# Norm vectors as 28 rows of 256 floats, spread over the partitions by TensorE, in place of nine broadcast loads

## What was changed

The host lays all norm vectors out as 28 rows of 256 floats, in the order norm_mix_g, norm_ffn_g, ln_g with ln_b for layer 0, the same for layer 1, then final_norm_g. One DMA on ScalarE's queue brings them into 28 partitions. To spread a vector, TensorE multiplies, for each of its rows, a column of the identity that is repeated 128 times (which selects the row) by the 28 rows, into 256 columns of PSUM; ScalarE copies the 1024 columns into the tile. This is done seven times: for gain_mix, for ln_g with ln_b, and for gain_ffn, in each layer, and for the final vector. The ring of dots, acts and coef shrinks from 32 to 16 columns. The spatial weights are still loaded by SyncE, on a semaphore of their own.

```diff
@@ -58,7 +58,8 @@
 LAG = 5
 BEHIND = 2
 DIAGS = 4
-RECENT = 32
+RECENT = 16
+ROW = 256
 ON_DVE_FROM = PICKS - SHARE
 ACC_AT = PICKS - 1
 WSLOTS = 4
@@ -82,7 +83,10 @@
 Q, KV, ZU, ZV, GA0, GA1, GB0, GB1, W_ATTN, W_GMLP, W_OUT0, W_OUT1, W_QRY0 = range(13)
 CHUNKS = W_QRY0 + 4
 HALF_W = KT * BANK // 2
-GAIN_LOADS = 16 * 5
+SPATIAL_LOADS = 16 * 2
+VEC_ROWS = DM // ROW
+LAYER_ROWS = 3 * VEC_ROWS
+GAIN_ROWS = DEPTH * LAYER_ROWS + VEC_ROWS
 ROUTES = 4
 R_HEADS = PH // ROUTES
 R_SIDES = SIDES // ROUTES
@@ -138,8 +142,7 @@
     return BANK if c < W_QRY0 else BANK // 2
 
 
-def build(nc, x, positions, norm_mix_g, w_halves, keys_t, attn_sinks, gmlp_ln_g, gmlp_ln_b, w_spatial_t, b_spatial,
-          norm_ffn_g, peer_uv, final_norm_g, out):
+def build(nc, x, positions, gain_rows, w_halves, keys_t, attn_sinks, w_spatial_t, b_spatial, peer_uv, out):
 
     with ExitStack() as ctx:
         def sb(name, shape, dt=F32):
@@ -171,6 +174,7 @@
         w_spT = sb("w_spT", [P, GG, P])
         gain_mix = sb("gain_mix", [P, DM])
         gain_ffn = sb("gain_ffn", [P, DM])
+        gain_src = sb("gain_src", [P, ROW])
         ln_g = sb("ln_g", [P, GW])
         ln_b = sb("ln_b", [P, GW])
         b_sp = sb("b_sp", [P, DEPTH, GG])
@@ -231,8 +235,10 @@
         x0_in = sem("x0_in")
         x1_in = sem("x1_in")
         small_in = sem("small_in")
-        mix_in = sem("mix_in")
         gains_in = sem("gains_in")
+        gains_ps = sem("gains_ps")
+        gains_taken = sem("gains_taken")
+        spatial_in = sem("spatial_in")
         w_landed = [sem(f"w_landed{s}") for s in range(WSLOTS)]
         early_landed = [sem(f"early_landed{j}") for j in range(len(EARLY))]
         w_used = sem("w_used")
@@ -295,11 +301,8 @@
         @block_ctx.sync
         def _(sp):
             def load_layer(l):
-                sp.dma_start(w_spT[0:CH, :, :], w_spatial_t[l, 0:CH]).then_inc(gains_in, 16)
-                sp.dma_start(w_spT[CH:P, :, CH:P], w_spatial_t[l, CH:P, :, CH:P]).then_inc(gains_in, 16)
-                sp.dma_start(ln_g[:, :], gmlp_ln_g[l, :].partition_broadcast(P)).then_inc(gains_in, 16)
-                sp.dma_start(ln_b[:, :], gmlp_ln_b[l, :].partition_broadcast(P)).then_inc(gains_in, 16)
-                sp.dma_start(gain_ffn[:, :], norm_ffn_g[l, :].partition_broadcast(P)).then_inc(gains_in, 16)
+                sp.dma_start(w_spT[0:CH, :, :], w_spatial_t[l, 0:CH]).then_inc(spatial_in, 16)
+                sp.dma_start(w_spT[CH:P, :, CH:P], w_spatial_t[l, CH:P, :, CH:P]).then_inc(spatial_in, 16)
 
             def load_half(n, l, c, j):
 
@@ -337,7 +340,6 @@
             sp.dma_start(h[0][:, :], x[0, 0:P, :]).then_inc(x0_in, 16)
             sp.dma_start(pos[:, :], positions[0].rearrange("(b p) -> p b", p=P),
                          allow_slow_non_contiguous=True).then_inc(x0_in, 16)
-            sp.dma_start(gain_mix[:, :], norm_mix_g[0, :].partition_broadcast(P)).then_inc(mix_in, 16)
             load_weights(0, 1)
             sp.dma_start(h[1][:, :], x[0, P:2 * P, :]).then_inc(x1_in, 16)
             load_weights(1, 2)
@@ -348,11 +350,8 @@
                              allow_slow_non_contiguous=True).then_inc(small_in, 16)
             load_weights(2, NUMBER[2, Q])
             sp.wait_ge(xf_ready, 2)
-            sp.dma_start(gain_mix[:, :], norm_mix_g[1, :].partition_broadcast(P)).then_inc(mix_in, 16)
             load_layer(1)
             load_weights(NUMBER[2, Q], len(ORDER))
-            sp.wait_ge(xm_ready, 4)
-            sp.dma_start(gain_mix[:, :], final_norm_g.partition_broadcast(P)).then_inc(mix_in, 16)
             for b in range(BLOCKS):
                 sp.wait_ge(y_ready, b + 1)
                 sp.dma_start(out[0, b * P:(b + 1) * P, :], xf[b][:, :]).then_inc(out_done, 16)
@@ -420,6 +419,14 @@
                     last = pe.transpose(ps[:, dst_bank * BANK + t * P:dst_bank * BANK + (t + 1) * P], src, ident[:, :])
                 last.then_inc(done, 1)
 
+            def spread_gains(first_row, n_bank):
+
+                for i in range(VEC_ROWS):
+                    last = pe.matmul(ps[:, n_bank * BANK + i * ROW:n_bank * BANK + (i + 1) * ROW],
+                                     ident[0:GAIN_ROWS, first_row + i:first_row + i + 1].to_broadcast([GAIN_ROWS, P]),
+                                     gain_src[0:GAIN_ROWS, :], start=True, stop=True)
+                last.then_inc(gains_ps, 1)
+
             def xm_transposes(d):
                 b = d % BLOCKS
                 pe.wait_ge(xm_ready, d + 1)
@@ -467,7 +474,7 @@
 
                 l, b = divmod(d, BLOCKS)
                 pe.wait_ge(ln_ready, d + 1)
-                pe.wait_ge(gains_in, GAIN_LOADS * (l + 1))
+                pe.wait_ge(spatial_in, SPATIAL_LOADS * (l + 1))
                 for g in range(GG):
                     last = pe.matmul(bank(1)[:, g * GD:(g + 1) * GD], w_spT[:, g, :],
                                      gv[:, g * GD:(g + 1) * GD], start=True, stop=True)
@@ -590,7 +597,11 @@
 
 
             pe.wait_ge(consts, 4)
+            pe.wait_ge(gains_in, 16)
+            spread_gains(0, 6)
             xm_transposes(0)
+            pe.wait_ge(gains_taken, 1)
+            spread_gains(2 * VEC_ROWS, 6)
             project_in(0, (Q, KV))
             xm_transposes(1)
             project_in(0, (ZU,))
@@ -609,6 +620,8 @@
             attn_branch(0)
             project_in(1, (KV,))
             merged_transposes(0)
+            pe.wait_ge(gains_taken, 2)
+            spread_gains(VEC_ROWS, 6)
             project_out(0, 0)
             project_out(0, 1)
             project_in(1, (Q,))
@@ -639,6 +652,8 @@
                     v_picks(e, 0, 8)
                     xm_transposes(d)
                     v_picks(e, 8, 9)
+                    if d == 2:
+                        pe.wait_ge(gains_taken, 6)
                     project_in(d, (Q,))
                     v_picks(e, 9, 13)
                     project_in(d, (KV,))
@@ -695,7 +710,22 @@
                 v_picks(e, 98, 102)
                 sides(d, 2)
                 sides(d, 3)
-                v_picks(e, 102, PICKS)
+                v_picks(e, 102, 106)
+                if e == 0:
+                    pe.wait_ge(qry_ready, ROUTES * (d + 1))
+                    spread_gains(LAYER_ROWS, 2)
+                    v_picks(e, 106, 110)
+                    spread_gains(LAYER_ROWS + VEC_ROWS, 4)
+                    v_picks(e, 110, 114)
+                    pe.wait_ge(gains_taken, 4)
+                    spread_gains(LAYER_ROWS + 2 * VEC_ROWS, 2)
+                    v_picks(e, 114, PICKS)
+                elif e == 2:
+                    pe.wait_ge(qry_ready, ROUTES * (d + 1))
+                    spread_gains(DEPTH * LAYER_ROWS, 2)
+                    v_picks(e, 106, PICKS)
+                else:
+                    v_picks(e, 106, PICKS)
             v_picks(STEPS - 1, 0, PICKS)
             v_picks(STEPS, 0, LAG)
 
@@ -712,6 +742,15 @@
                 roots[0] += 1
                 act.wait_ge(sq_in, roots[0])
                 act.activation(stat[:, 1:2], stat[:, 0:1], ACT.Sqrt).then_inc(sq_out, 1)
+
+            def take_gain(n, n_bank, dst):
+                act.wait_ge(gains_ps, n)
+                act.activation(dst[:, :], bank(n_bank, dst.shape[1]), ACT.Copy).then_inc(gains_taken, 1)
+
+            def take_ln(n, n_bank):
+                act.wait_ge(gains_ps, n)
+                act.activation(ln_g[:, :], bank(n_bank), ACT.Copy)
+                act.activation(ln_b[:, :], bank(n_bank + 1), ACT.Copy).then_inc(gains_taken, 1)
 
             def take_xm(d):
                 b = d % BLOCKS
@@ -847,9 +886,12 @@
                                        scale=coef[:, c0 + i:c0 + i + 1]).then_inc(diag_ready, 1)
 
 
+            act.dma_start(gain_src[0:GAIN_ROWS, :], gain_rows).then_inc(gains_in, 16)
             root()
+            take_gain(1, 6, gain_mix)
             take_xm(0)
             root()
+            take_ln(2, 6)
             act.wait_ge(rope_args, 1)
             act.activation(sin[:, :, :], ang[:, :, :], ACT.Sin)
             act.activation(cos[:, :, :], turn_n[:, :, :], ACT.Sin).then_inc(rope_tab, 1)
@@ -869,6 +911,7 @@
             take_attnT(0)
             take_kv(1)
             take_mergedT(0)
+            take_gain(3, 6, gain_ffn)
             root()
             take_q(1)
             take_xfT(0)
@@ -960,8 +1003,22 @@
                 gelus(e, 98, 102)
                 take_sides(d, 2)
                 take_sides(d, 3)
-                gelus(e, 102, 116)
+                if e == 0:
+                    gelus(e, 102, 104)
+                    take_gain(4, 2, gain_mix)
+                    gelus(e, 104, 108)
+                    act.wait_ge(xf_ready, 2)
+                    take_gain(5, 4, gain_ffn)
+                    gelus(e, 108, 116)
+                elif e == 2:
+                    gelus(e, 102, 104)
+                    take_gain(7, 2, gain_mix)
+                    gelus(e, 104, 116)
+                else:
+                    gelus(e, 102, 116)
```

(17 more changed lines are left out.)

## What the kernel has to compute

```python
def rms_norm(x, g):
    return x * rsqrt(mean(x * x, -1) + 1e-6) * g

def layer_norm(x, g, b):
    return (x - mean(x)) * rsqrt(var(x) + 1e-6) * g + b

def reference(x, positions, norm_mix_g, w_in, attn_sinks, gmlp_ln_g, gmlp_ln_b, w_spatial, b_spatial,
              w_attn_branch, w_gmlp_branch, w_out, norm_ffn_g, peer_w_query, peer_sub_keys,
              peer_u, peer_v, final_norm_g):
    h = x                                             # (1, 256, 1024)
    for l in range(2):
        xn = rms_norm(h, norm_mix_g[l])
        q, k, v, z_gmlp, g_a, g_b = split(xn @ w_in[l])      # 512, 128, 128, 1024, 1024, 1024
        attn = sliding_window_attention(partial_rope(q), partial_rope(k), v, attn_sinks[l])
        spat = gmlp_spatial_gating(z_gmlp, gmlp_ln_g[l], gmlp_ln_b[l], w_spatial[l], b_spatial[l])
        merged = sigmoid(g_a) * (attn @ w_attn_branch[l]) + sigmoid(g_b) * (spat @ w_gmlp_branch[l])
        h = h + merged @ w_out[l]
        h = h + peer(rms_norm(h, norm_ffn_g[l]), peer_w_query[l], peer_sub_keys[l], peer_u[l], peer_v[l])
    return rms_norm(h, final_norm_g)

# peer: 8 heads; per head the top 16 of 128 x 128 product keys; for each token and pick e:
#   out += gate * gelu(x . u[e]) * v[e]
```

## Where the time went without the edit

| | before |
|---|---|
| time, median of 3 runs | 1680.1 us (1679.25 to 1680.23) |
| the profiled execution's own time | 1679.27 us |
| its span | 1677.5 us |
| TensorE matmul busy | 1297.7 us (77%) |
| VectorE busy | 1151.8 us (69%) |
| ScalarE busy | 497.3 us (30%) |
| GpSimd busy | 610.5 us (36%) |
| bytes moved by DMA | 676.03 MB, mean 403 GB/s |
| the expert gathers among them | 536.90 MB, 77.8% of the DMA engines' span |
| chain that ended last | DMA 40%, PE 31%, DVE 18%, issue 5%, ACT 4%, POOL 1% |
| ln_b loads | 2 of 256 KB, 19.5 us to landing |
| load of the final vector | 1 of 512 KB, issued at 1239.3 us, 15.1 us to landing |

### Profiler output for the unedited kernel

How to read it: one execution, slowest core, us unless ns; L and a number is a source line. 1 busy time by engine, 2 the same in 40 slices (tenths; PEclk the granted TensorE clock), 3 DMA queues, 4 the chain that set the end, 5 groups by cost and what they waited for, 6 DMA issues and landing times.

```text
span 1677.5 us, 13033 instructions
## 1 busy us (share of the span) xinstructions
PE 1297.7 (77%) x3828; PEld 642.3 (38%) x3828; DVE 1151.8 (69%) x2442; ACT 497.3 (30%) x1440; POOL 610.5 (36%) x523
## 2 busy tenths in 40 slices
PE   7998987887964878788886599778798557777654
PEld 3553633434721433333562244334374222222221
DVE  2227799755778767765679866775559888866666
ACT  2213343422222324422223223442223223322222
POOL 0002234442434333343234533243335545455541
PEclk9999998998978888899897799889899978888997
DMA  9988999999999999999999999999999999999995
GB/s 343 385 341 300 362 419 404 420 419 420 410 419 420 419 421 419 421 413 421 397 418 420 419 415 419 421 385 414 420 406 419 421 419 420 415 421 421 420 420 234
DMA packets 96566, 676.03 MB, mean 403 GB/s; under 512 B 12528, under 2 KB 12528, under 8 KB 15344
## 3 DMA queue, kind: packets, MB, share of 16 engines
q0 software_dynamic: 73728, 536.90, 77.8%
q1 hardware_dynamic: 22768, 138.30, 20.6%
HBM read 674.12 MB, written 1.05 MB: 402 GB/s over the span
## 4 chain that ended last, share of the span: by engine, by line
DMA 40%; PE 31%; DVE 18%; issue 5%; ACT 4%; POOL 1%; SPq 0%; DVEq 0%; POOLq 0%; ACTq 0%
DMA uv_ring<-in_peer_uv,ids 40%; PE ps L586 13%; PE ps L414 10%; DVE uv_ring L1235 7%; PE ps L542 4%; DVE h L1247 4%; PE ps L501 2%; POOL uv_ring L390 1%; ACT diag L846 1%; ACT coef L836 1%; PE ps L420 1%; ACT probs L764 1%; PE ps L492 1%; DVE pair_i L1132 1%; ACT acts L832 1%
## 5 line engine op out<-in xcount | busy, mean ns | idle before, releaser
L586 PE MATMUL ps<-uv_ring,diag 128*128 128x512 f32 x1488 | 798.2, 685 | 325.1 <-ACT diag L846 306.9
L390 POOL DMA_INDIRECT uv_ring<-in_peer_uv,ids x512 | 609.0, 1189 | 1038.4 <-PE ps L586 623.4
L1235 DVE SCALAR_TENSOR_TENSOR uv_ring<-xf,uv_ring 128x1024 f32<-128x1024 f32 x512 | 623.5, 1224 | 347.5 <-DMA uv_ring<-in_peer_uv,ids 341.3
L586 PEld LDWEIGHTS ps<-uv_ring,diag 128*128 128x128 f32 x1488 | 307.8, 217 | 764.4 <-ACT diag L846 381.0
L832 ACT ACTIVATE acts<-dots 128x2 f32<-128x2 f32 x256 | 52.1, 204 | 951.3 <-DVE uv_ring L1235 951.1
L414 PE MATMUL ps<-w_ring,xT 128*128 128x512 f32 (+1 forms) x576 | 246.9, 584 | 6.4 <-ACT xT L789 5.3
L1247 DVE SCALAR_TENSOR_TENSOR h<-uv_ring,coef,h 128x1024 f32<-128x1024 f32 x140 | 179.4, 1281 | 34.2 <-ACT coef L836 34.0
L414 PEld LDWEIGHTS ps<-w_ring,xT 128*128 128x128 f32 x576 | 111.9, 196 | 136.1 <-issue 124.6
L846 ACT ACTIVATE diag<-ident,coef 128x128 f32<-128x128 f32 x372 | 135.8, 396 | 9.7 <-PE ps L586 1.7
L836 ACT ACTIVATE coef<-acts,gates 128x1 f32<-128x1 f32 x512 | 123.0, 287 | 8.5
L542 PEld LDWEIGHTS ps<-xT,w_ring 128*128 128x128 f32 x1024 | 117.5, 193 | 7.5 <-issue 6.1
(11 more groups left out here) (136 smaller groups left out, 652.6 us busy)
## 6 DMA issues: line engine op xcount, KB each, us to landing
w_ring<-in_w_halves SPq DMA_DIRECT2D x112, 1024.0 KB, 9.3
uv_ring<-in_w_halves SPq DMA_DIRECT2D x8, 1024.0 KB, 9.3
uv_ring<-in_peer_uv,ids POOLq DMA_INDIRECT x512, 15.1
w_ring<-in_w_halves SPq DMA_DIRECT2D x8, 512.0 KB, 10.9
keysT<-in_keys_t SPq DMA_DIRECT2D x2, 1024.0 KB, 11.9
h<-in_x SPq DMA_DIRECT2D x2, 512.0 KB, 7.2
gain_mix<-in_norm_mix_g SPq DMA_DIRECT2D x2, 512.0 KB, 10.4
gain_ffn<-in_norm_ffn_g SPq DMA_DIRECT2D x2, 512.0 KB, 21.7
```

Of the source, the lines that this page charges most:

```text
L390: pool.indirect_dma_start(out=uv_ring[:, n % RING, :, :].rearrange("p t d -> p (t d)"), out_offset=None, in_=peer_uv, in_offset=bass.Indir ...
L586: mm = pe.matmul(acc[:, j * BANK:(j + 1) * BANK], diag[:, i % DIAGS, :], uv_ring[:, n % RING, 1, j * BANK:(j + 1) * BANK], start=(c == 1), ...
L1235: vec.scalar_tensor_tensor(out=row, in0=xf[n // PICKS % BLOCKS][:, :], scalar=1.0, in1=row, op0=ALU.mult, op1=ALU.mult, accum_out=dots[:, ...
```

## Measured

The edit hardly moved the run time (-0.47%).

| | before | after |
|---|---|---|
| time, median | 1680.1 us (1678.29 to 1680.68, 5 runs) | 1671.23 us (1670.47 to 1672.59, 5 runs) |
| ratio to before | | 0.9953, 95% interval 0.9943 to 0.9964 |
| span of the profiled execution | 1677.5 us | 1669.4 us |
| TensorE matmul busy | 1297.7 us | 1305.7 us |
| ScalarE busy | 497.3 us | 504.0 us |

The kernel is faster by 8.9 us in the medians, and by 7.9 us (6.0 to 9.6) by the ratio. The forecast was 1674.8 us, in a range of 1671.5 to 1679 us.

What follows compares the result with a forecast made beforehand. The prediction took DMA to bound the kernel behind the first 160 us or so. From 1680.1 us it took 5.0 us for fewer bytes and 0.3 us at the start, giving 1674.8 us, between 1671.5 and 1679.

Steps and rivals of the forecast that it cites:

- the 5.3 us of the forecast: Whole kernel: the forecast gain, 5.0 us from fewer broadcast bytes and 0.3 us at the start.
- The DMA engines bound the kernel behind the first 160 us.: After about 160 us DMA sets the time, so a byte less is time less while gathers are queued.
- 2.10 MB fewer, at 413 to 420 GB/s, are 5.0 us.: From layer 1 on: removing broadcast loads of gain_mix, gain_ffn, ln_g, ln_b and the final vector saves 5.0 us.
- At the start 0.3 us are gained.: Kernel start: gain_mix ready earlier and TensorE awake earlier save 0.3 us, the second spread perhaps overrunning its gap.
- The 1536 KB of layer 0 are worth nothing.: First layer: the other 1536 KB of broadcasts land while TensorE bounds the kernel, so nothing is counted for them.
- TensorE is up to speed earlier, since it works earlier.: Kernel start: the spread has TensorE awake earlier, part of the 0.3 us gain.
- gain_mix comes about 0.5 us sooner.: Kernel start: VectorE waits for gain_mix until 8.17 us; its spread and copy were to end at about 7.7 us.
- In layer 1 the queue of gathers covers spreads and copies.: Layer 1: some 3.5 us on TensorE and 4 us on ScalarE fall where queued gathers hide them.
- The strongest way to a slower time, that spreads and copies starve the ring of the gathers (1684 us),: Copies and spreads ahead of the diag chain each hold the ring 1 to 2 us: 1684 us; slower given 0.07.

## Afterwards

### Why the forecast had the direction right and the size wrong

The kernel became 8.9 us faster in the medians and 7.9 us by the ratio. 1674.8 us was forecast, between 1671.5 and 1679; the median is 1671.23 us, and 1672.2 us by the ratio. **The larger part of the gain, 5.7 us, has nothing to do with the norm vectors: the change shifted the rings of the gathers and of the weights in SBUF by 832 bytes, and the DMA engines, which bound the kernel, fill them faster there.** The kernel before with only its tiles placed as after took 1672.6 us against 1679.4 us (ratio 0.9966, 0.9952 to 0.9979); with only an unused tile of 64 bytes ahead of the rings it took 1673.9 us against 1679.3 us (0.997). The rest is two terms of opposite sign: fewer bytes, about 4 to 6.5 us won, and the spreads in layer 0, which make the first dot product start about 3 us later. How much of this lag is left at the end no run measured alone; by the ratios, the place of the tiles (5.7 us) and the bytes (4.2 us) together give 2.0 us more than the 7.9 us measured, which is within their intervals.

That the time came out near the forecast is luck in part. Without the shift of the rings the change would have been worth about 2 us (an estimate, 7.9 less 5.7 us), not the 5.3 us of the forecast; a gain that nobody had counted stood in for what the spreads cost.

The steps of the forecast, one by one:

- *The DMA engines bound the kernel behind the first 160 us.* Right. Their share of busy time is 0.99 from 160 to 420 us and 1.01 to 1.02 from there to 1640 us in both traces.
- *2.10 MB fewer, at 413 to 420 GB/s, are 5.0 us.* Borne out. The kernel before without the later broadcasts, with nothing in their place, took 4.2 us less (2.4 to 5.9 by the interval of the ratio), and its dot products move ahead in two steps, 4.0 us where the vectors of layer 1 were loaded and 1.3 us where the final one was. The kernel after has the same two steps, 5.1 and 1.4 us.
- *At the start 0.3 us are gained.* Wrong, and the sign too: the first dot product starts 3.15 us later. The forecast priced a spread at 1.1 us, as four matmuls, but a float32 matmul stands in the trace as two instructions: its price of 12.73 us was that of 16 calls that show as 32. And it took an average over a stretch that gets faster on the way: at 12.35 us eight instructions of 256 columns took 3.77 us, at 95.47 us 1.99 us. So the spread of ln_g and ln_b does not fit into a wait of 1.11 us and delays the first projection from 13.48 to 16.05 us. The spread of gain_ffn (at 95.47 us, 1.99 us long) stands in another wait that was 1.11 us before, and adds 0.7 us to the lag. With the spread of ln_g and ln_b moved behind the projections of Q and KV it cost about the same, since nothing covers it there: the projection of ZU began at 29.14 us against 29.34 us in the kernel after and 26.93 us before.
- *The 1536 KB of layer 0 are worth nothing.* No run tried this alone. The DMA share of the first 20 us fell from 0.89 to 0.67, and the first dot product came no sooner for it.
- *TensorE is up to speed earlier, since it works earlier.* It did not show. In the kernel after the last slow weight load (0.34 us instead of 0.19 us) stands at 19.6 us, in the kernel before at 17.1 us, although TensorE had worked from 3.44 to 7.19 us.
- *gain_mix comes about 0.5 us sooner.* It did not: VectorE could go on at 8.28 us instead of 8.17 us. The spread took 3.75 us instead of 1.1 us and ended at 7.19 us, and the copy on ScalarE began at 7.22 us. It did so too where the root ahead of it was done earlier (in the run with the second spread moved back it began at 6.82 us), so the spread held it, not the root.
- *In layer 1 the queue of gathers covers spreads and copies.* Borne out. From dot product 104 to the end, without the step of the final vector, the kernel after gains 5.5 us, and the kernel before with its tiles placed as after, which has no spread, gains 5.6 us.
- *The strongest way to a slower time, that spreads and copies starve the ring of the gathers (1684 us),* did not come about, as the same 5.5 and 5.6 us show.
- *What was missing:* the forecast read the diff for operations and bytes only. Two lines of it, the ring of dots, acts and coef cut from 32 to 16 columns and the new tile gain_src, were priced at nothing. They move the rings from 32 to 96 bytes behind a boundary of 256 bytes, and that alone was worth 5.7 us.

The pace shows how the two kinds of gain differ. Two rows, one of each kernel, are of a stretch in which only gathers run (first of the kernel before; columns: us, then PE, PEld, DVE, ACT, POOL, granted clock, DMA share, GB/s):

```profile
1560.00:1640.00 80.00, 46.62 (x92) 17.64 (x93) 48.73 (x71) 19.32 (x71) 37.82 (x31) 0.95 1.01 420
```

```profile
1560.00:1640.00 80.00, 51.94 (x96) 19.76 (x95) 49.07 (x72) 19.69 (x72) 40.16 (x32) 0.90 1.01 422
```

The DMA share is 1.01 in both; the rate differs, by 0.5%. A share of 1 doesn't say that nothing can be gained: it counts time, not bytes. Fewer bytes show as a step at the place of the transfer; a better rate shows as a slope over the whole stretch, here 5.5 us over some 1150 us.

The inputs in HBM were the rival. With the five norm inputs packed into one and all broadcasts kept, the kernel took 1679.0 us against 1679.4 us (ratio 1.0, 0.9991 to 1.0009), so their place has no part in it that could be seen.

### What to carry to other kernels

Before costing a change, look at what it does to the addresses of the large DMA targets: tiles that are added or resized ahead of them shift them, and in a kernel that DMA bounds this can outweigh the change itself. Put such rings on a boundary of 256 bytes first (23 us of 1679 here, for an unused tile of 224 bytes), and compare variants only with the rings in the same place. Whether a boundary of 64 or 128 bytes would do as well is open: the two slower places, 32 and 96 bytes, are on neither. And price work that is to hide in a wait at the instruction count of the trace and at the pace of that very stretch, against the length of the wait: a spread of 3.77 us did not fit into 1.11 us.

### What the runs showed of the hardware

- The rate at which full DMA engines fill SBUF changed with the place of the target within 256 bytes. With rings that begin 32, 96 and 0 bytes behind a boundary of 256 bytes, the row of 1300 to 1560 us has 419, 421 and 426 GB/s, and the kernel took 1679.3, 1673.9 and 1656.3 us, with the same loads and instructions and only an unused tile between them. Other places were not tried.
- The Trainium skill, "DMA: Bandwidth & Descriptors", section "How a descriptor splits into AXI transactions", states that a transaction has to start on a boundary of 256 bytes, and that a descriptor that doesn't begin on one starts its first transaction at the boundary below, the bytes ahead of it being fetched unused and costing beats of 32 bytes. By that rule, if it is applied to the side that is written, as an estimate, a row of 8192 bytes takes 256 beats from a boundary, 257 from 32 bytes behind it and 259 from 96 bytes behind it, that is 0.4% and 1.2% more. The measurements agree that the boundary is best, but not on the sizes: the kernel with 32 bytes is 1.4% slower than on the boundary, the one with 96 bytes 1.1%, so that 96 is the better of the two. What makes that order was not tried.
- The matmuls of the first microseconds take twice their later time (in the kernel after, eight of 256 columns take 3.75 and 3.77 us at 3.44 and 12.35 us, and 1.99 us at 95.47 us), while the granted clock of the first 20 us reads 1.00 (2.4 GHz) in both traces (first of the kernel before, then after):

```profile
0.00:20.00 20.00, 8.46 (x18) 4.37 (x19) 8.09 (x31) 3.99 (x5) 1.48 (x11) 1.00 0.89 294
```

```profile
0.00:20.00 20.00, 13.29 (x29) 8.36 (x30) 8.77 (x35) 6.08 (x8) 1.48 (x11) 1.00 0.67 222
```

In the row of the kernel after, 29 matmuls take 13.29 us at a clock of 1.00. The first record of the granted clock in the trace stands only at 20.1 us, and in the kernel before at 17.8 us, each within 0.8 us behind the start of the last slow weight load (19.6 and 17.1 us). So the 1.00 ahead of it rests on no record: that column can't be used to see the slow start, and durations of the same shape can.
